# Where TensorE waits for the unit matrix, who loads the constants, and where one projection tile is multiplied

## What was changed

At the seams TensorE's wait for the unit matrix moves behind the held tile's first ticks. In the second attention seven constants move from SyncE's queue to GpSimd's, behind the first lot of rows, and the loads of the other rows then wait for the first turning. The last projection tile (eight ticks) leaves RWKV for the front of the tail, around the first turnings. The gated-delta stage has three more points, all at its end; RWKV's preparation begins three points earlier and has three more at its end.

```diff
@@ seam, tensor
+                if mixed:
+                    mm.pe(pe, n_held - 2)
                 pe.wait_ge(const_in, 16)
                 if mixed:
-                    mm.pe(pe, n_held - 2)
                     for g in range(NB - 1):
@@ odd_mix, sync
                 sp.dma_start(ident[:, :], C["ident"]).then_inc(ident_in, 16)
-                sp.dma_start(bf[:, :], bcast_rows(b_f)).then_inc(const_in, 16)
-                sp.dma_start(causal[:, :, :], ...).then_inc(const_in, 16)
-                for t, c in ((before, "before"), (upto, "upto"), (after, "after"), (ones, "ones")):
-                    sp.dma_start(t[:, :], C[c]).then_inc(const_in, 16)
-                sp.dma_start(pick[:, :, :], ...).then_inc(const_in, 16)
                 mm.sp(sp, n_all)
@@ odd_mix, gpsimd, after the load of the rows from column c0
+                    if c0 == 0:
+                        pool.dma_start(bf[:, :], bcast_rows(b_f)).then_inc(const_in, 16)
+                        ... (the same seven)
+                        pool.wait_ge(turner.turned, 1)
@@ gdn
-        pace = Pace(mm, n_all, 6 + NU + 3 + 4 * MT + NQ * (4 * MT + 2 * len(LEVELS)) + 6)
+        pace = Pace(mm, n_all, 6 + NU + 3 + 4 * MT + NQ * (4 * MT + 2 * len(LEVELS)) + 9)
-                pace.pe(pe, 6)
+                pace.pe(pe, 9)
@@ rwkv_prepare (28 points in all)
-                pace.pe(pe, 12)
+                pace.pe(pe, 9)
                 pe.wait_ge(s["const_in"], 16 * 11)
...
-                pace.pe(pe, 3)
+                pace.pe(pe, 6)
@@ rwkv_prepare, vector (scalar: 11 to 8, 3 to 6)
-                pace.dve(dve, 8)
+                pace.dve(dve, 5)
                 dve.wait_ge(s["x_in"], 48)
...
-                pace.dve(dve, 2)
+                pace.dve(dve, 5)
@@ tail, tensor (scalar and vector alike)
+                mm.pe(pe, 2)
                 turn(0)
+                mm.pe(pe, 3)
                 turn(1)
+                mm.pe(pe, n_held - 5)
                 turned(0)
                 mm.pe(pe, 2 * n_glu)
@@ tail, gpsimd: rows of the projection are loaded once their tiles are stored
+                    stored_rows(c0, c0 + TN)
@@ program
-                rwkv(nc, "rwk", a, mm, for_gdn + for_rwkv, late[5:], ...)
-                tail(nc, "tail", mm, rows, glu, ...)
+                rwkv(nc, "rwk", a, mm, for_gdn + for_rwkv, late[5:-1], ...)
+                tail(nc, "tail", mm, rows, late, glu, ...)
```

More of the change, by code:

```diff
@@ L1066, in _ @@
                 sp.dma_start(ident[:, :], C["ident"]).then_inc(ident_in, 16)
-                sp.dma_start(bf[:, :], bcast_rows(b_f)).then_inc(const_in, 16)
-                sp.dma_start(causal[:, :, :], C["causal"].rearrange("(m p) n -> p m n", p=P)).then_inc(const_in, 16)
-                for t, c in ((before, "before"), (upto, "upto"), (after, "after"), (ones, "ones")):
-                    sp.dma_start(t[:, :], C[c]).then_inc(const_in, 16)
-                sp.dma_start(pick[:, :, :], C["pick"].rearrange("a (b c) -> a b c", b=N_D)).then_inc(const_in, 16)
                 mm.sp(sp, n_all)
@@ L1079, in _ @@
                     pool.dma_start(pr[:, :, c0:c1], prv[:, :, c0:c1]).then_inc(arrived, 16)
+                    if c0 == 0:
+                        pool.dma_start(bf[:, :], bcast_rows(b_f)).then_inc(const_in, 16)
+                        pool.dma_start(causal[:, :, :], C["causal"].rearrange("(m p) n -> p m n", p=P)).then_inc(const_in, 16)
+                        for t, c in ((before, "before"), (upto, "upto"), (after, "after"), (ones, "ones")):
+                            pool.dma_start(t[:, :], C[c]).then_inc(const_in, 16)
+                        pool.dma_start(pick[:, :, :], C["pick"].rearrange("a (b c) -> a b c", b=N_D)).then_inc(const_in, 16)
+                        pool.wait_ge(turner.turned, 1)
                 mm.wait_stored(pool, values)
@@ L1515, in _ @@
                 root(NQ - 1)
-                pace.act(act, 3)
+                pace.act(act, 6)
             @block.tensor
@@ L1792, in _ @@
                 normed(NQ - 1)
-                pace.dve(dve, 3)
+                pace.dve(dve, 6)
 def rwkv_prepare(nc, name, C, mm, needed, behind, padded, mu, w0, w_up, a0, a_up, k_k, k_a, r_k, al, be, ka, rh, vv, bonus, carry):
@@ L1893, in exps @@
                     st.tell(last, s["c_read"])
-                pace.act(act, 11)
+                pace.act(act, 8)
                 tanh(0)
@@ L2745, in load, with tail @@
         pool.dma_start(self.yt[:, :, :], self.yg.rearrange("(m p) d -> p m d", p=P)).then_inc(self.y_in, 16)
-def tail(nc, name, mm, early, glu, branch, last, proj, oa, ob, glu_b, gate_b, x, norm, out):
+def tail(nc, name, mm, early, late, glu, branch, last, proj, oa, ob, glu_b, gate_b, x, norm, out):
     K, NBR = S_W, 3
@@ L2798, in tail @@
             t.rows, t.rows_in = xt, (res_in, 16)
+        n_held = ticks(late[-1:])
         n_glu, n_br, n_last = ticks(glu[:1]), ticks(branch[:1]), ticks(last)
@@ L2807, in _ @@
                 mm.sp_out(sp)
-                mm.sp(sp, 2 * n_glu + len(order) * n_br + n_last)
+                mm.sp(sp, n_held + 2 * n_glu + len(order) * n_br + n_last)
                 mm.sp_out(sp)
@@ L2816, in _, with stored_rows @@
             def _(pool):
+                def stored_rows(c0, c1):
+                    mm.wait_stored(pool, [t for t in late if t.c0 < c1 and c0 < t.c0 + t.w])
                 def gates(i):
                     n, j = order[i]
-                    c0 = ORDER[j] * D + n * TN
-                    pool.dma_start(gt[:, i % SLOTS, :, :], rowsv(proj)[:, :, O_GL + c0:O_GL + c0 + TN]).then_inc(gate_in[i % SLOTS], 16)
+                    c0 = O_GL + ORDER[j] * D + n * TN
+                    stored_rows(c0, c0 + TN)
+                    pool.dma_start(gt[:, i % SLOTS, :, :], rowsv(proj)[:, :, c0:c0 + TN]).then_inc(gate_in[i % SLOTS], 16)
                     pool.dma_start(gbt[:, i % SLOTS, :], bcast_rows(gate_b[ORDER[j], n * TN:(n + 1) * TN])).then_inc(gate_in[i % SLOTS], 16)
                 pool.dma_start(ab[:, :, :], rowsv(oa)).then_inc(a_in, 16)
+                stored_rows(O_SZ, O_SZ + K)
                 pool.dma_start(z[:, :, :], rowsv(proj)[:, :, O_SZ:O_SZ + K]).then_inc(z_in, 16)
@@ L2905, in _ @@
                 copies = lambda i: turner.copy_hi(act, plan[i], base[i])
+                mm.act(act, 2)
                 copies(0)
+                mm.act(act, 3)
                 copies(1)
+                mm.act(act, n_held - 5)
                 mm.act(act, 2)
@@ L2988, in _ @@
                     t.dve_takes = branch_out
+                mm.dve(dve, 2)
                 copies(0)
+                mm.dve(dve, 3)
                 copies(1)
+                mm.dve(dve, n_held - 5)
                 mm.dve(dve, n_glu)
@@ L3092, in program @@
                 rows = TailRows(ph, yg, a)
-                rwkv(nc, "rwk", a, mm, for_gdn + for_rwkv, late[5:], proj, *rw, carry, rp["lnx_w"], rp["lnx_b"], ob, rows.load)
-                tail(nc, "tail", mm, rows, glu, branch, out2, proj, oa, ob, p2["s5_glu_b"], p2["gate_b"], x3, a["final_norm_w_2"], out[0])
+                rwkv(nc, "rwk", a, mm, for_gdn + for_rwkv, late[5:-1], proj, *rw, carry, rp["lnx_w"], rp["lnx_b"], ob, rows.load)
+                tail(nc, "tail", mm, rows, late, glu, branch, out2, proj, oa, ob, p2["s5_glu_b"], p2["gate_b"], x3, a["final_norm_w_2"], out[0])
 def constants():
```

## What the kernel has to compute

```python
def layer_even(x, norm_g, w_in, w_out):            # top-k and dilated attention; layer_odd is built alike
    h = rmsnorm(x, norm_g)
    ... = split_cols(h @ w_in, SPLIT0)
    return x + (y * jax.nn.silu(gate)) @ w_out

def layer_odd(x, norm_g, w_in, b_f, w_out):        # "second attention"
    qc, kc, vc, qd, kd, vd, fl, gate = split_cols(h @ w_in, SPLIT1)
    o_c = stick_breaking_attention(qc, kc, vc)
    o_d = forgetting_attention(qd, kd, vd, jax.nn.log_sigmoid(fl + b_f))
    ...

def second_block(...):
    proj = rms_norm(x, norm_w) @ w_in
    (g_qkv, g_z, g_b, g_a, r_feat, r_z, s_u, s_z, gate_logits) = _split_cols(proj, SPLIT_SIZES)
    o_a, o_b, o_c = gdn_branch(...), rwkv7_branch(...), s5_branch(...)
    branch_proj = jnp.einsum('blnc,ncd->blnd', jnp.stack([o_a, o_b, o_c], axis=2), w_branch)
    gates = jax.nn.sigmoid(gate_logits.reshape(bsz, seq, 3, D_MODEL) + gate_b)
    x = x + jnp.sum(gates * branch_proj, axis=2) @ w_out
    return rms_norm(x, final_norm_w)
```

## Baseline

| | before |
|---|---|
| median of three executions | 2580.07 us (2579.01 to 2581.05) |
| the profiled execution, its time | 2580.46 us |
| its span | 2578.7 us |
| mean granted TensorE clock | 0.972 |
| PE busy | 2361.1 us, 92% |
| DVE busy | 1631.0 us, 63% |
| ACT busy | 1064.9 us, 41% |
| one 128x512 matmul of the stream, mean | 387 to 400 ns |
| bytes moved | 482.57 MB, mean 187 GB/s |

### One profiled run, no edit

The page is one execution under the profiler, slowest core; times in us unless marked ns, Lnnn a source line. Parts: engine busy times, 40 slices in busy tenths (PEclk is TensorE's granted clock), DMA queues, the critical chain, the costliest instruction groups (busy, mean ns, idle before and its releaser), DMA issues. The chain is left out here.

```text
span 2578.7 us, 30922 instructions
## 1 busy us (share of the span) xinstructions
PE 2361.1 (92%) x12028; PEld 1970.1 (76%) x12028; DVE 1631.0 (63%) x2354; ACT 1064.9 (41%) x1442; POOL 112.6 (4%) x185
## 2 busy tenths in 40 slices
PE   7999788999997979999999989987989999989997
PEld 6888666877786868877777767875778888867876
DVE  5664864558883546669996964646934555557764
ACT  4445444444444535553323633223542222234443
POOL 0000001010000010000001000010010000010000
PEclk9999999999998999999999999999999999989998
DMA  7666237666876448665555523248673332267753
GB/s 226 190 189 182 86 111 262 220 199 227 284 258 232 160 135 310 210 221 195 198 184 196 197 86 115 87 180 300 219 293 127 97 96 82 95 241 233 261 181 120
DMA packets 224610, 482.57 MB, mean 187 GB/s; under 512 B 15136, under 2 KB 53649, under 8 KB 219729
## 3 DMA queue, kind: packets, MB, share of 16 engines
q1 hardware_dynamic: 202368, 374.45, 44.3%
q0 software_dynamic: 22096, 106.15, 11.2%
HBM read 423.15 MB, written 57.40 MB: 186 GB/s over the span
## 5 line engine op out<-in xcount | busy, mean ns | idle before, releaser
L156 DVE TENSOR_TENSOR mm_lo<-mm_raw,mm_hi 128x1024 fp32r<-128x1024 f32 (+4 forms) x672 | 792.6, 1186 | 536.8 <-ACT mm_hi L149 528.0
L149 ACT CAST mm_hi<-mm_raw 128x1024 fp32r<-128x1024 f32 (+4 forms) x672 | 682.1, 1019 | 858.8 <-PE mm_acc L239 818.4
L239 PE MATMUL mm_acc<-mm_hi,mm_aT_hi 128*128 128x512 f32 (+5 forms) x2208 | 884.3, 400 | 75.8 <-DVE mm_lo L156 32.6
L239 PE MATMUL mm_acc<-mm_hi,mm_aT_lo 128*128 128x512 f32 (+5 forms) x2208 | 856.3, 388 | 0.0
L239 PE MATMUL mm_acc<-mm_lo,mm_aT_hi 128*128 128x512 f32 (+5 forms) x2208 | 855.1, 387 | 0.0
L239 PEld LDWEIGHTS mm_acc<-mm_hi,mm_aT_hi 128*128 128x128 f32 x2208 | 424.5, 192 | 171.2 <-DVE mm_lo L156 45.1
L239 PEld LDWEIGHTS mm_acc<-mm_hi,mm_aT_lo 128*128 128x128 f32 x2208 | 423.5, 192 | 77.9
L239 PEld LDWEIGHTS mm_acc<-mm_lo,mm_aT_hi 128*128 128x128 f32 x2208 | 424.9, 192 | 68.0 <-issue 1.0
L239 PE MATMUL mm_acc<-mm_hi,in_yT_hi 128*128 128x512 f32 x256 | 101.6, 397 | 3.0 <-DVE mm_lo L156 3.0
L239 PE MATMUL mm_acc<-mm_hi,in_yT_lo 128*128 128x512 f32 x256 | 100.5, 393 | 0.0
L239 PE MATMUL mm_acc<-mm_lo,in_yT_hi 128*128 128x512 f32 x256 | 100.5, 392 | 0.0
(11 more groups left out here) (596 smaller groups left out, 2439.9 us busy)
## 6 DMA issues: line engine op xcount, KB each, us to landing
mm_raw<-in_w_in SPq DMA_DIRECT2D x384, 512.0 KB, 5.2
mm_raw<-in_w_out SPq DMA_DIRECT2D x96, 512.0 KB, 5.2
mm_raw<-in_w_in SPq DMA_DIRECT2D x72, 464.0 KB, 4.2
mm_raw<-in_w_branch SPq DMA_DIRECT2D x48, 512.0 KB, 5.6
proj<-mm_stage SPq DMA_DIRECT2D x46, 512.0 KB, 3.1
mm_raw<-in_w_in SPq DMA_DIRECT2D x32, 416.0 KB, 4.9
home_tab<-s5t_tab POOLq DMA_DIRECT2D x4, 2048.0 KB, 9.5
s_tab<-home_tab POOLq DMA_DIRECT2D x8, 1024.0 KB, 5.7
```

Source lines behind the costliest of these rows:

```text
L149: self.nc.scalar.copy(self.hi[:, c % RING, :, 0:t.w], self.raw[:, c % RAW, :, 0:t.w]).then_inc(self.hi_done, 1)
L156: self.nc.vector.tensor_tensor(self.lo[:, c % RING, :, 0:t.w], self.raw[:, c % RAW, :, 0:t.w], self.hi[:, c % RING, :, 0:t.w].bitcast(F32) ...
L239: last = nc.tensor.matmul(self.acc[s][m][:, 0:t.w], t.aT[a][:, k, m * P:(m + 1) * P], b[:, c % RING, k - k0, 0:t.w], start=(k == 0 and fir ...
```

## On the chip

Change in run time: -0.39%.

| | before | after |
|---|---|---|
| median | 2580.56 us (2579.01 to 2582.05, 4 runs) | 2568.72 us (2564.06 to 2577.08, 4 runs) |
| ratio | | 0.9961, 95% interval 0.9945 to 0.9978 |
| profiled execution, its time and span | 2580.46, 2578.7 us | 2577.08, 2575.3 us |
| mean granted TensorE clock of it | 0.972 | 0.972 |

The change wins 11.8 us by the medians (10 by the ratio), about half of the 23 forecast. The profiled execution of after is the slowest of its four, 8 us over the median: the others had a mean clock of 0.975 to 0.977.

The account below looks back on a forecast made before the run. TensorE, busy for 92% of the span, was taken to bound the kernel, leaving its idle time at stage borders to win. The terms 15 + 4 + 3 - 4 + 5 = 23 us gave 2557 us, range 2545 to 2569 us.

Parts of the forecast that it names:

- The tile's move: Last projection tile from RWKV to the tail: 3 us won in the tail, RWKV's own waits grow by an estimated 4 us.
- RWKV loses those ticks as filling: In RWKV: without the eight moved ticks its own waits, 4.3 us the largest entry, grow by an estimated 4 us.
- The tail's part: In the tail: eight ticks hide TensorE's 4.5 us of waits for the turned rows; 3 us won.
- The price of a tick: In RWKV and the tail: each of the eight moved ticks was taken to cost 4.7 us.
- The way to the other side: RWKV bound by its chain of small products: not shortened, tail grows 37 us, about 2594 us; slower given 0.03.
- The seams: Two waits for the unit matrix, 21.0 us: 19 us become free, 2 us given back per seam, 15 us won.
- the step to the first turning: Second seam: six held ticks of 3.7 us, from 955 on, end near 977.
- The gate rows: Second seam: they let Silu start only at 972.48, so some of the freed time is given back.
- The second attention: Its start: loads 6.5 us earlier win 5 us, the later second lot of rows takes back 1 us.
- The points at the ends: Ends of the gated-delta and preparing stages: more points cover part of 13.4 us spent at borders; 5 us won.

## Afterwards

### Why the prediction was half right: the ticks taken out of RWKV did not leave with their time

The forecast was 2557 us, the time 2568.72 us: 11.8 us won of the 23 forecast. That the time lies just inside the stated range of 2545 to 2569 us is luck, since one term of the sum was off by as much as the whole gain. The main cause of the gap is the moved projection tile. With the tile put back into RWKV and everything else changed, the kernel takes 2556.70 us, 12.0 us less; with the tile move alone the kernel before takes 13.7 us more (2591.94 against 2578.26 us).

**The tile's move, forecast at 1 us lost (4 in RWKV, 3 won in the tail), is the step that failed: it lost 12 to 14.** "RWKV loses those ticks as filling" was the right mechanism; its size, an estimated 4 us from the waits that RWKV had, was wrong. Waits that show in a trace are what the filling did not cover. The table has the stretch from RWKV's first own product to its last, and the stretch from there to a turning in the tail behind all moved ticks; "idle" is the sum of TensorE's waits in the timeline of the first one. A tick, twelve matmuls of the projection, is 2.7 us; of the 72 given to RWKV 61 fall in the first stretch.

| ticks given to RWKV (in the stretch) | kernel | its profiled execution against its median, us | RWKV, us | TensorE idle, us | clock | behind it, us |
|---|---|---|---|---|---|---|
| 80 (69) | before, one tile more | -7.0 | 391.6 | 19.8 | 0.99 | 65.5 |
| 72 (61) | before | +2.2 | 374.3 | 21.0 | 0.98 | 66.2 |
| 72 (61) | changed, tile back | +0.2 | 374.3 | 22.4 | 0.99 | 66.4 |
| 64 (55) | before, tile moved | +1.1 | 370.4 | 28.3 | 0.97 | 86.4 |
| 64 (55) | changed | +8.4 | 374.9 | 30.2 | 0.96 | 86.1 |
| 56 (48) | changed, two tiles moved | +1.5 | 362.6 | 35.1 | 0.95 | 106.8 |

From 72 to 64 ticks the first stretch loses six, 16 us of work, and is shorter by 3.9 us or not at all. With the move alone the idle time grows by 7.3 us, and the clock falls from 0.98 to 0.97, which by estimate costs up to 4 us over 370; that explains 11 of the 12 us that are missing. In the changed kernel against the one with the tile back it is 7.8 us of idle time and 0.03 of clock, up to 11 us; the two overlap, since 17 us are missing there, and this execution was itself 8.4 us over its median. The mean clock is a mix of the two levels, 1.2 and 2.4 GHz: with fewer large matmuls between RWKV's small ones TensorE waits more, and more of the stage runs at 1.2. The Trainium skill, in "TensorE: Matmul & The Clock Gate", section "What's actually happening", says that the throttled state is the default and that activity releases it; these clocks agree. How much of the clock's share follows from the waits, and how much from the smaller work itself, was not tried apart.

About half of the new idle time is of a kind that the forecast had no term for: a wait for RWKV's own loads. For the rows `rw_rh` TensorE waited nothing before and 3.9 us with the tile moved alone, 1.4 us with the tile back and 5.7 us in the changed kernel. The filling had hidden their arrival. Whether asking for them earlier would bring these 4 us back was not tried.

**The tail's part, forecast at 3 us won, brought nothing.** Of the eight moved ticks seven more fall in the stretch behind RWKV, 18.9 us of work, and it grew by 19.9 to 20.2 us. TensorE's waits there did not shrink but went from 9.3 us (4.56 at the border, then 1.01, 1.24, 0.64 and 1.89) to 11.1 (0.52, 4.91 at the border, 1.06, 1.06 and 3.52). The ticks cover some of the waits for turned rows, but the largest, at the border, cannot be filled by a tick behind it, and a later tick waits longer for VectorE's part of its weights (3.52 where it had been 1.89).

```profile
2264.10 0.77 PE L239 MATMUL mm_acc<-mm_hi,mm_aT_hi 128*128 128x512 f32 x1 [4.91 <-PEq L54]
...
2314.80 0.50 PE L239 MATMUL mm_acc<-mm_hi,tail_bT_hi 128*128 128x512 f32 x1 [3.52 <-DVE mm_lo L156]
```

The loss does not simply go on with the next tile. With a second tile moved to the tail the kernel takes 2576.35 us, 7.6 more than with one, while the stretch behind RWKV grew by 20.7 us: 13 us came back for 21.6 us of work taken away. By the same working the first tile gave back 6 to 8 us (12.0 to 13.7 us lost against 19.7 to 20.2 grown). Why the second gives back more was not found.

**The price of a tick, 4.7 us, was wrong.** It was worked out from the mean duration of a matmul, 0.39 us; the records overlap, and the starts are 0.22 to 0.23 us apart, so a tick is 2.7 us. The Trainium skill, in "TensorE: Matmul & The Clock Gate", section "Wait — 56ns, not 53.3ns?", has 215.7 ns from start to start at 512 columns and full clock; the trace agrees within 15 ns. A product could have told it: the kernel's 672 ticks of 4.7 us would be 3158 us, more than the whole span of 2579 us.

**The way to the other side**, RWKV shortened by nothing and the tail grown by eight ticks, 37 us, had the mechanism nearly right. RWKV got shorter by a quarter of its missing work or less, and the tail grew in full; but at 2.7 us a tick that growth is 20 us, the net loss 12 to 14, and the other parts outweigh it.

**The seams, forecast at 15 us, won 12.9** when the wait for the unit matrix alone was moved behind the held ticks (2565.33 against 2578.26 us); the uncertainty of 4 us covers the forecast. In the second seam the step to the first turning was wrong: the held tile's ticks start 2.1 us apart, not 3.7, so TensorE reached the sixth at 952, before its weights, which SyncE asks for only behind the border; it waited until 956.22. The gate rows, feared as the limit, were there at 949.21.

**The second attention, forecast at 4 us, won about 6.6**, by difference (21.6 us for all but the tile, less 12.9 for the seams and 2.1 for the points); it was not run alone, and the difference carries the uncertainty of three measurements. The traces agree: from the load of the unit matrix to the first eviction behind the stage's end border it took 175.9 us with the seams alone and 169.2 in the changed kernel.

```profile
772.38 0.46 SPq L1067 DMA_DIRECT2D odd_ident<-in_const_ident  x1
...
948.27 1.11 ACT L201 ACTIVATE mm_stage<-mm_acc,mm_row_scale 128x416 f32<-128x416 f32 x2 [2.08 <-PEq L54]
```

In the changed kernel:

```profile
771.95 0.46 SPq L1067 DMA_DIRECT2D odd_ident<-in_const_ident  x1
...
941.14 1.11 ACT L201 ACTIVATE mm_stage<-mm_acc,mm_row_scale 128x416 f32<-128x416 f32 x2 [2.10 <-PEq L54]
```

TensorE's wait for ScalarE's copies went from 7.6 to 2.8 us and that for the unit matrix from 3.4 to 0.8, and the later second lot of rows cost nothing that shows.

**The points at the ends, forecast at 5 us, won 2.1 when moved alone, within its uncertainty.** The border behind the preparation fell from 5.89 to 1.05 us, but the one behind the gated-delta stage did not shrink (3.29 us before, 3.89 with the points moved). The preparation's first turning then waited 4.76 us for its constants, and the gated-delta stage's first product waited 6.1 us for its taps, where it had been 3.4.

The parts other than the tile add to 21.6 us where 24 were forecast. That this sum came out so close is in part luck: the second attention won 2.6 us more than forecast, and the seams and the points 2.1 and 2.9 less. Only the tile's move missed by more than 3 us.

### What to carry to other kernels

Work that fills a stage of small dependent products costs that stage less than its own time: here 72 ticks cost RWKV 374 us, 64 cost 370 to 375, 56 cost 363, 80 cost 392, where eight ticks are 21.6 us of work. Taking filling out brings back less than its work (6 to 8 us for the first eight ticks, 13 for the next), whereas it costs its full price where it goes, and a stage's visible waits do not show those that the filling hides, among them the arrival of the stage's own loads. Price a matmul by the distance of the starts, not by the length of its record. Ask at a border both what the first work needs and when its loads are issued; here, starting a stage's own work earlier moved much of the wait to its constants.

### What the runs showed of the hardware that was not expected

The clock of a stage depended on how much other work was spread through it: in RWKV 0.99 with 80 ticks, 0.98 and 0.99 with 72, 0.96 and 0.97 with 64, 0.95 with 56, while the idle time rose from 19.8 to 35.1 us. The four timed executions of the changed kernel, 2564.06, 2568.31, 2569.14 and 2577.08 us, had mean clocks of 0.977, 0.975, 0.976 and 0.972, the slowest with the lowest. The kernel with the tile back spread over only 3.6 us in six executions.
